# RMSNorm statistics moved into the residual projections of a hybrid decoder, and the first matmul group behind a norm split into eight waits

## The chip, the cores and the metric

The kernel runs on the 8 cores of one Trainium2 chip. Every core runs the same program on its own prompt of 2048 tokens and its own 16 of the 128 sample sequences (4 tokens each). No core waits for another. The metric is the device time in microseconds of the slowest core.

## The reference, cut to what matters

The model has two layers of width 1024. Each layer has three sub-layers, each of which begins with an RMSNorm and ends with a residual projection; a last RMSNorm gives the output.

```python
def rmsnorm(x, g):
    y = x * lax.rsqrt(jnp.mean(x * x, axis=-1, keepdims=True) + EPS)
    return y * g

# one layer
h = rmsnorm(x, g_mix)
z = h @ w_in                       # 8192 columns: mixers A to D and four gates
m = g_a * y_a + g_b * y_b + g_c * y_c + g_d * y_d
x = x + m @ w_mix_out
q = rmsnorm(x, g_xattn) @ w_q
o = ...                            # 4 heads over 256 memory tokens
x = x + o @ w_xo
up = causal_dwconv(rmsnorm(x, g_ffn) @ w_up, ...)   # 2 x 2816 columns, width 3
x = x + (silu(fa) * fb) @ w_down
```

## The kernel before, in words

**Layout.** Activations are transposed: features lie on the 128 partitions, in 8 chunks of 128, and tokens on the free axis. XT [128, 8, 512] is the residual stream in float32, HB the normed input of the next matmuls in bfloat16, SQ a scratch of squares. The weights are the stationary operand of every large matmul and are streamed from memory for every tile, as bfloat16, through five slots of 8 KB per partition (`load_w`, L305), by DMAs on the POOL queue.

**Loops.** A core goes through five token tiles one after the other: three of 512 prompt tokens, and two of 288 (256 prompt tokens and 8 sample sequences of 4 tokens). For each tile it runs both layers, and then the final norm. Within a layer the order is norm1, mixers A, B, C, D, merge, mixer projection (`mixout`), attention norm, q, attention, attention output (`xo`), FFN norm, up projection with convolution, down projection.

**Order of the work.** The program is a list of operations per engine (`Prog`), each engine executes its list in order, and waits are derived from named regions that an operation reads and writes: `x0` to `x7` for the chunks of XT, `hb0` to `hb7` for those of HB, `sq` for SQ as a whole, `ps0` to `ps7` for the PSUM banks. `next_ps` hands out the eight banks in turn. `mm` (L292, its matmuls at L299) puts a whole accumulation group into PE's list as one operation, and so gives it one set of waits ahead of its first matmul.

**The norm** (`rmsnorm`, L415). ACT squares all of XT (8 chunks in one instruction, L417). PE multiplies the eight chunks of squares by a matrix of ones over 1024, into one bank, which leaves the mean square on every partition (L419, recorded at L299). ACT takes Ln (L420) and Exp with a factor of -0.5 (L421). DVE writes HB chunk by chunk (L428), or the output in the final norm (L433). The first group that reads HB names all of `hb0` to `hb7` among its reads: `zmm` (L484) in mixer A and for q, and the same lines in the up projection (L821).

**The residual projection** (`proj_residual`, L712) is used for `mixout`, `xo` and `down`. It has eight output chunks. For each, PE runs a group of 8 matmuls (22 in `down`), and DVE adds the bank to the chunk of XT (L721). Its own code has no operation of ACT.

**Other lines in the rows below.** L441 is a Square of one chunk into SQ, part of the LayerNorm statistics of the mixers. The merge (L686 to L710) alternates groups of four matmuls on a mixer's output (YIN) with groups of eight on HB for the gates, whose weights (w_in) are loaded by units of four gate chunks.

Of the kernel before, what the change touches and what calls it, by code (L numbers as in the profile page):

```python
# [8 lines left out]
AF = mybir.ActivationFunctionType  # L9
# [141 lines left out]
EPS = 1e-6  # L151
# [36 lines left out]
def build_program(tile_sel=None, nlayers=NL):  # L188
# [52 lines left out]
    with st:  # L241
# [3 lines left out]
        XT = sb("XT", [128, 8, NT])  # L245
        HB = sb("HB", [128, 8, NT], BF16)
        SQ = sb("SQ", [128, 8, NT], BF16)
        PPt = sb("PP", [128, NPP])
        IDENT = sb("IDENT", [128, 128])
        ONES = sb("ONES", [128, 3, 128], BF16)  # L250
# [13 lines left out]
        STAT = [sb(f"STAT{i}", [128, NT]) for i in range(2)]  # L264
# [9 lines left out]
        PS = [st.enter_context(nc.psum_tensor(f"PS{i}", [128, 512], F32)) for i in range(8)]  # L274

        P = Prog(nc)
        cnt = dict(ps=0, slot=0, gs=0, scr=0)

        def R(name, n):
            return [f"{name}{i}" for i in range(n)]  # L280

        def next_ps():
            b = cnt["ps"] % 8
            cnt["ps"] += 1
            return b

        def next_gs():
            b = cnt["gs"] % 4
# [3 lines left out]
        def mm(ps_ap, pairs, reads, psreg):  # L292
            pairs = list(pairs)

            def fn(e):
                n = len(pairs)
                ins = None
                for i, (l, r) in enumerate(pairs):
                    ins = e.matmul(ps_ap, l, r, start=(i == 0), stop=(i == n - 1))  # L299
                return ins  # L300
            P.op("pe", fn, reads=reads, writes=[psreg])
# [112 lines left out]

        def rmsnorm(tc, gname, l, out_bf=True, out_fn=None):  # L415
            N = tc.N
            P.op("act", lambda e: e.activation(SQ[:, :, 0:N], XT[:, :, 0:N], AF.Square), reads=R("x", 8), writes=["sq"])  # L417
            pb = next_ps()
            mm(PS[pb][:, 0:N], [(ONES[:, 0, :], SQ[:, c, 0:N]) for c in range(8)], reads=["sq", "ones"], psreg=f"ps{pb}")  # L419
            P.op("act", lambda e: e.activation(STAT[0][:, 0:N], PS[pb][:, 0:N], AF.Ln, bias=EPS), reads=[f"ps{pb}"], writes=["stat0"])  # L420
            P.op("act", lambda e: e.activation(STAT[0][:, 0:N], STAT[0][:, 0:N], AF.Exp, scale=-0.5), reads=["stat0"], writes=["stat0"])  # L421
            for c in range(8):
                if l is None:
                    g = PPt[:, NL * PPL + c: NL * PPL + c + 1]
                else:
                    g = ppc(l, gname, c)
                if out_fn is None:
                    P.op("dve", lambda e, c=c, g=g: e.scalar_tensor_tensor(out=HB[:, c, 0:N], in0=XT[:, c, 0:N], scalar=g,  # L428
                                                                           in1=STAT[0][:, 0:N], op0=ALU.mult, op1=ALU.mult),
                         reads=[f"x{c}", "stat0", "pp"], writes=[f"hb{c}"])  # L430
                else:
                    oap, oreg = out_fn(c)
                    P.op("dve", lambda e, c=c, g=g, oap=oap: e.scalar_tensor_tensor(out=oap, in0=XT[:, c, 0:N], scalar=g,  # L433
                                                                                    in1=STAT[0][:, 0:N], op0=ALU.mult, op1=ALU.mult),
                         reads=[f"x{c}", "stat0", "pp"], writes=[oreg])
# [44 lines left out]
        def layer(tc, l):  # L480
# [2 lines left out]

            def zmm(wv, wr, jj):  # L484
                pb = next_ps()
                mm(PS[pb][:, 0:N], [(wv[:, kc, jj * 128:(jj + 1) * 128], HB[:, kc, 0:N]) for kc in range(8)],
                   reads=[wr] + R("hb", 8), psreg=f"ps{pb}")
                return pb

            def win_unit(u):  # L490
# [220 lines left out]

            def proj_residual(w_l, src_fn, src_regs, nk):  # L712
                ncol = 512 if nk == 8 else 128
                for u in range(1024 // ncol):
                    wv, wr = load_w(wsrc(w_l, u * ncol, ncol), nk, ncol)
                    for jj in range(ncol // 128):
                        o = u * (ncol // 128) + jj
                        pb = next_ps()
                        mm(PS[pb][:, 0:N], [(wv[:, kc, jj * 128:(jj + 1) * 128], src_fn(kc)) for kc in range(nk)],
                           reads=[wr] + src_regs, psreg=f"ps{pb}")  # L720
                        P.op("dve", lambda e, pb=pb, o=o: e.tensor_tensor(out=XT[:, o, 0:N], in0=XT[:, o, 0:N], in1=PS[pb][:, 0:N], op=ALU.add),  # L721
                             reads=[f"ps{pb}", f"x{o}"], writes=[f"x{o}"])

            P.tag = "mixout"
            proj_residual(w_mix[l], lambda kc: MB[:, kc, 0:N], R("mb", 8), 8)
# [81 lines left out]
            for u in range(11):  # L807
                s = cnt["slot"] % NSLOT
                cnt["slot"] += 1
                wv = WS[s][:, 0:4096].rearrange("p (k a n) -> p k a n", k=8, a=2)  # L810
                src = w_up[l].rearrange("(k p) (a n) -> p k a n", p=128, a=2)[:, :, :, u * 256:(u + 1) * 256]
                for a_ in range(2):
                    P.dma("pool", lambda e, wv=wv, src=src, a_=a_: e.dma_start(out=wv[:, :, a_, :], in_=src[:, :, a_, :]),  # L813
                          key=f"w{s}", writes=[f"ws{s}"])
                wr = f"ws{s}"
                conv_regs = {}
                for jj in range(2):
                    for a in range(2):
                        j = a * 22 + 2 * u + jj
                        pb = next_ps()  # L820
                        mm(PS[pb][:, 0:N], [(wv[:, kc, a, jj * 128:(jj + 1) * 128], HB[:, kc, 0:N]) for kc in range(8)],  # L821
                           reads=[wr] + R("hb", 8), psreg=f"ps{pb}")
                        r = cnt["scr"] % 4
                        cnt["scr"] += 1
                        P.op("act", lambda e, r=r, pb=pb, j=j: e.activation(flat(tc, 1, r), PS[pb][:, 0:N], AF.Identity,  # L825
                                                                            bias=ppc(l, "ffn_conv_b", j), scale=ppc(l, "ffn_conv_w", j * 3 + 2)),
                             reads=[f"ps{pb}", "pp"], writes=[sq_(1, r)])
                        for sg in segs:
                            T = sg.T
                            if sg.kind == "p":  # L830
                                hsrc, hreg = HF[:, l, j, :], f"hf{l}"
                            else:
                                hsrc, hreg = HFS[:, j, sg.s0:sg.s0 + sg.S, :], "hfs"
                            P.op("act", lambda e, r=r, hsrc=hsrc, sg=sg: e.copy(ext(sg, 0, r, 2, 0, 2), hsrc), reads=[hreg], writes=[sq_(0, r)])  # L834
                            P.op("act", lambda e, r=r, pb=pb, sg=sg, T=T: e.copy(ext(sg, 0, r, 2, 2, 2 + T), fseg(sg, PS[pb][:, 0:N])), reads=[f"ps{pb}"], writes=[sq_(0, r)])  # L835
                            P.op("act", lambda e, r=r, hsrc=hsrc, sg=sg, T=T: e.copy(hsrc, ext(sg, 0, r, 2, T, T + 2)), reads=[sq_(0, r)], writes=[hreg])
                        for k in range(2):
                            wk = ppc(l, "ffn_conv_w", j * 3 + k)
                            for sg in segs:
                                T = sg.T  # L840
                                P.op("dve", lambda e, r=r, wk=wk, k=k, sg=sg, T=T: e.scalar_tensor_tensor(out=fseg(sg, flat(tc, 1, r)), in0=ext(sg, 0, r, 2, k, k + T),  # L841
                                                                                                             scalar=wk, in1=fseg(sg, flat(tc, 1, r)),
                                                                                                             op0=ALU.mult, op1=ALU.add),
                                     reads=[sq_(0, r), sq_(1, r), "pp"], writes=[sq_(1, r)])
                        conv_regs[(jj, a)] = r
                    ra, rb = conv_regs[(jj, 0)], conv_regs[(jj, 1)]
                    g = next_gs()
                    P.op("act", lambda e, ra=ra, g=g: e.activation(GS[g][:, 0:N], flat(tc, 1, ra), AF.Silu), reads=[sq_(1, ra)], writes=[f"gs{g}"])
                    fa, fr = fin_ap(2 * u + jj)
                    P.op("dve", lambda e, rb=rb, g=g, fa=fa: e.tensor_tensor(out=fa, in0=GS[g][:, 0:N], in1=flat(tc, 1, rb), op=ALU.mult),  # L850
                         reads=[f"gs{g}", sq_(1, rb)], writes=[fr])
# [147 lines left out]
```

How the kernel before makes its waits and increments, by code:

```python
                def body(eng):  # L122
                    for i, o in enumerate(self.ops[engname]):
                        for t in o["waits"]:
                            s, v = resolve(t)
                            eng.wait_ge(s, v)
                        if o["kind"] == "w":
                            continue
                        inst = o["fn"](eng)
                        if o["kind"] == "d":
                            inst.then_inc(dsems[o["key"]], 16)
                        elif o["signal"]:
                            s, v = resolve(("e", engname, i))
                            inst.then_inc(s, 1)
```

## Time and profile before

| What | Value |
|---|---|
| Median of the runs | 5514.03 us (2 runs, 5376.23 and 5651.83) |
| Profiled execution | 5356.1 us |
| Its span on the slowest core | 5354.5 us |
| Spans of the eight cores | 5291.7 to 5354.5 us |
| PE busy | 3339.6 us, 62% |
| DVE busy | 2022.4 us, 38% |
| ACT busy | 1737.0 us, 32% |
| POOL busy | 842.8 us, 16% |
| Read from HBM | 991.74 MB, 189 GB/s |

The span runs from the first to the last instruction of the slowest core. A busy share is an average over the span, and says nothing of a single stage. A row of a stage gives the stretch in us from the span's start, its length, the busy time (and number of instructions) of PE, PE's weight loads, DVE, ACT and POOL, the granted share of PE's clock, the mean busy share of the 16 DMA engines, and GB/s. In a row of a timeline the idle time in brackets is that of the engine just before the instruction, with what released it. PE's ends are modelled: a burst of matmuls ends a little after the next could have begun.

### The profile page before, as it was taken

How to read it: one execution, taken by the hardware profiler on the slowest of the kernel's cores; microseconds unless marked ns; L12 is line 12 of the kernel's file. 1: busy time of each engine (PE TensorE's matmuls, PEld its weight loads, DVE VectorE, ACT ScalarE, POOL GpSimd, SP SyncE). 2: the span in 40 equal slices, each digit the busy share in tenths (PEclk: the TensorE clock that was granted, in tenths of full speed). 3: DMA queues.
4: the chain of work that ended last, by engine and by line, in shares of the span. 5: the costliest groups of instructions: out<-in, count | busy, mean ns of one | idle time of the engine just before them, and what ended most of it. 6: DMA issues, size and time to landing. Idle time of an engine off the chain costs nothing.

```text
span 5354.5 us, 56698 instructions; the slowest of 8 cores (5291.7 to 5354.5 us)
## 1 busy us (share of the span) xinstructions
PE 3339.6 (62%) x17557; PEld 1725.0 (32%) x17752; DVE 2022.4 (38%) x3635; ACT 1737.0 (32%) x4160; POOL 842.8 (16%) x682
## 2 busy tenths in 40 slices
PE   3787777767687876788777753555264335453545
PEld 1333333323233322333333332333143224332333
DVE  2336334614462454336234612252234313341225
ACT  1324332623263243325231621152114321251125
POOL 2101201120122012101201120023012200130011
PEclk7888888888898988889888876777587767677677
DMA  8677758866796767677657879897879699999999
GB/s 149 87 107 87 77 78 114 92 101 86 103 105 81 100 88 100 87 110 90 77 82 103 98 91 60 128 144 81 59 109 156 81 65 117 131 97 69 100 133 107
DMA packets 890471, 526.02 MB, mean 98 GB/s; under 512 B 389312, under 2 KB 853824, under 8 KB 889792
## 3 DMA queue, kind: packets, MB, share of 16 engines
q0 software_dynamic: 723088, 487.89, 74.5%
q1 hardware_dynamic: 167088, 34.49, 6.5%
q8 instruction: 149, 2.44, 0.2%
q14 instruction: 146, 1.20, 0.1%
HBM read 991.74 MB, written 18.44 MB: 189 GB/s over the span
## 4 chain that ended last, share of the span: by engine, by line
PE 39%; DMA 19%; ACT 15%; DVE 14%; issue 7%; SPq 4%; another core or an unknown queue 1%; ACTq 0%; POOL 0%; DVEq 0%; POOLq 0%
PE PS L299 39%; DMA WS<-w_in 8%; DVE S L841 4%; SPq L461 3%; ACT S L835 2%; DVE HB L428 2%; ACT S L825 2%; ACT SQ L417 2%; DMA S<-cvN 2%; DVE GS L749 2%; DMA WS<-w_xo 2%; DMA S<-st_b 2%; DMA WS<-w_mv 1%; DVE S L662 1%
## 5 line engine op out<-in xcount | busy, mean ns | idle before, releaser
L299 PE MATMUL PS<-HB,WS 128*128 128x512 bf16 (+1 forms) x9159 | 1920.8, 368 | 724.1 <-DVE HB L428 211.3
L299 PEld LDWEIGHTS PS<-HB,WS 128*128 128x128 bf16 x9280 | 959.8, 105 | 1646.0 <-issue 881.5
L299 PE MATMUL PS<-S,WS 128*128 128x512 bf16 (+3 forms) x4224 | 733.0, 335 | 411.2 <-DVE S L850 180.2
L841 DVE SCALAR_TENSOR_TENSOR S<-S,PP 128x256 f32<-128x256 f32 (+1 forms) x1232 | 654.6, 532 | 200.3 <-ACT S L835 108.7
L299 PEld LDWEIGHTS PS<-S,WS 128*128 128x128 bf16 x4264 | 395.6, 102 | 748.4 <-issue 469.0
L307 POOL DMA_DIRECT2D WS<-w_in x160 | 141.1, 882 | 1932.3 <-PE PS L299 1919.6
L697 ACT ACTIVATE GS<-PS 128x512 f32<-128x512 f32 (+1 forms) x320 | 167.1, 523 | 695.4 <-PE PS L299 675.7
L417 ACT ACTIVATE SQ<-XT 128x4096 bf16<-128x4096 f32 (+1 forms) x35 | 105.7, 3019 | 845.3 <-DVE XT L721 753.7
L299 PE MATMUL PS<-SQ,ONES 128*128 128x512 bf16 (+1 forms) x432 | 152.0, 522 | 359.1 <-ACT SQ L417 241.5
L813 POOL DMA_DIRECT2D WS<-w_up x220 | 192.5, 886 | 959.3 <-PE PS L299 888.0
L721 DVE TENSOR_TENSOR XT<-XT,PS 128x512 f32<-128x512 f32 (+1 forms) x240 | 142.7, 595 | 507.1 <-PE PS L299 507.1
L825 ACT ACTIVATE S<-PS,PP 128x512 f32<-128x512 f32 (+1 forms) x440 | 304.7, 692 | 80.9 <-PE PS L299 80.4
L543 POOL TENSOR_TENSOR WS<-IDENT,PP 128x3968 bf16<-128x3968 f32 x40 | 272.1, 6817 | 288.0 <-PE PS L299 286.6
L299 PE MATMUL PS<-YIN,WS 128*128 128x512 bf16 (+1 forms) x1266 | 304.2, 365 | 4.7 <-DVE S L700 4.0
L703 DVE TENSOR_TENSOR GS<-PS,GS 128x512 f32<-128x512 f32 (+1 forms) x240 | 143.5, 598 | 405.4 <-ACT GS L697 222.0
L835 ACT COPY S<-PS 128x256 f32<-128x256 f32 (+1 forms) x616 | 253.8, 412 | 55.1 <-ACT S L834 2.4
L428 DVE SCALAR_TENSOR_TENSOR HB<-XT,PP,STAT 128x512 bf16<-128x512 f32 (+1 forms) x240 | 146.0, 680 | 303.0 <-ACT STAT L421 303.0
L447 DVE TENSOR_TENSOR STAT<-PS,STAT 128x512 f32<-128x512 f32 (+1 forms) x20 | 12.0, 598 | 551.5 <-PE PS L299 551.5
L307 POOL DMA_DIRECT2D WS<-w_down x80 | 107.4, 1342 | 606.3 <-PE PS L299 606.3
L299 PEld LDWEIGHTS PS<-SQ,ONES 128*128 128x128 bf16 x440 | 54.0, 131 | 441.3 <-issue 431.0
L299 PEld LDWEIGHTS PS<-YIN,WS 128*128 128x128 bf16 x1280 | 134.4, 105 | 124.9 <-issue 18.7
L749 DVE RECIPROCAL GS<-PS 128x512 f32<-128x512 f32 (+1 forms) x40 | 108.4, 2710 | 163.7 <-PE PS L299 163.7
(123 smaller groups left out, 2517.8 us busy)
## 6 DMA issues: line engine op xcount, KB each, us to landing
WS<-w_in POOLq DMA_DIRECT2D x160, 1024.0 KB, 16.0
WS<-w_up POOLq DMA_DIRECT2D x220, 512.0 KB, 11.7
WS<-w_down POOLq DMA_DIRECT2D x80, 704.0 KB, 10.1
WS<-w_mix_out POOLq DMA_DIRECT2D x20, 1024.0 KB, 22.5
WS<-w_q POOLq DMA_DIRECT2D x20, 1024.0 KB, 12.2
WS<-w_xo POOLq DMA_DIRECT2D x20, 1024.0 KB, 19.6
S<-ckT POOLq DMA_DIRECT2D x32, 512.0 KB, 8.1
S<-cvN POOLq DMA_DIRECT2D x32, 512.0 KB, 11.0
```

The lines of the kernel that those rows point to most:

```text
L299: ins = e.matmul(ps_ap, l, r, start=(i == 0), stop=(i == n - 1))
L307: P.dma("pool", lambda e: e.dma_start(out=view, in_=src_ap), key=f"w{s}", writes=[f"ws{s}"])
L417: P.op("act", lambda e: e.activation(SQ[:, :, 0:N], XT[:, :, 0:N], AF.Square), reads=R("x", 8), writes=["sq"])
L428: P.op("dve", lambda e, c=c, g=g: e.scalar_tensor_tensor(out=HB[:, c, 0:N], in0=XT[:, c, 0:N], scalar=g, in1=STAT[0][:, 0:N], op0=ALU.mult ...
L461: P.dma("sp", lambda e, c=c, sg=sg: e.dma_start(out=ext(sg, blk, c, H, 0, H), in_=st_d_ap[l, :, c, sg.s0:sg.s0 + sg.S, :]), key=f"in_S{blk ...
L543: P.op("pool", lambda e, dw=dw, wofs=wofs: e.tensor_tensor(out=dw, in0=IDENT[:, :].unsqueeze(1).broadcast_to([128, 31, 128]), in1=PPt[:, w ...
L697: P.op("act", lambda e, pg=pg, g=g: e.activation(GS[g][:, 0:N], PS[pg][:, 0:N], AF.Sigmoid), reads=[f"ps{pg}"], writes=[f"gs{g}"])
L749: P.op("dve", lambda e, pd=pd, g=g, n=n: e.reciprocal(GS[g][:, 0:n], PS[pd][:, 0:n]), reads=[f"ps{pd}"], writes=[f"gs{g}"])
L813: P.dma("pool", lambda e, wv=wv, src=src, a_=a_: e.dma_start(out=wv[:, :, a_, :], in_=src[:, :, a_, :]), key=f"w{s}", writes=[f"ws{s}"])
L825: P.op("act", lambda e, r=r, pb=pb, j=j: e.activation(flat(tc, 1, r), PS[pb][:, 0:N], AF.Identity, bias=ppc(l, "ffn_conv_b", j), scale=ppc ...
L835: P.op("act", lambda e, r=r, pb=pb, sg=sg, T=T: e.copy(ext(sg, 0, r, 2, 2, 2 + T), fseg(sg, PS[pb][:, 0:N])), reads=[f"ps{pb}"], writes=[s ...
L841: P.op("dve", lambda e, r=r, wk=wk, k=k, sg=sg, T=T: e.scalar_tensor_tensor(out=fseg(sg, flat(tc, 1, r)), in0=ext(sg, 0, r, 2, k, k + T), ...
```

## The change

A projection now also makes the statistics of the norm that follows it. For each output chunk, after DVE's add, ACT squares that chunk, and PE multiplies the squares by the ones matrix, into a bank that is held for the whole projection. The norm takes that bank if there is one, and goes on with Ln; only the norm at the head of each tile still squares XT by itself. The first group that reads HB after a norm is entered as eight operations of one matmul each, and each waits for its own chunk of HB alone.

```diff
+        held = set()
+        state = dict(pending_stat=None, fresh_hb=False)
         def next_ps():
...
+        def hb_mm(ps_ap, lhs_fn, wr, psreg):
+            N_ = ps_ap.shape[-1]
+            if state["fresh_hb"]:
+                state["fresh_hb"] = False
+                for kc in range(8):
+                    P.op("pe", lambda e, kc=kc: e.matmul(ps_ap, lhs_fn(kc), HB[:, kc, 0:N_], start=(kc == 0), stop=(kc == 7)),
+                         reads=[wr, f"hb{kc}"], writes=[psreg])
+            else:
+                mm(ps_ap, [(lhs_fn(kc), HB[:, kc, 0:N_]) for kc in range(8)], reads=[wr] + R("hb", 8), psreg=psreg)
...
         def rmsnorm(tc, gname, l, out_bf=True, out_fn=None):
             N = tc.N
-            P.op("act", lambda e: e.activation(SQ[:, :, 0:N], XT[:, :, 0:N], AF.Square), reads=R("x", 8), writes=["sq"])
-            pb = next_ps()
-            mm(PS[pb][:, 0:N], [(ONES[:, 0, :], SQ[:, c, 0:N]) for c in range(8)], reads=["sq", "ones"], psreg=f"ps{pb}")
+            if state["pending_stat"] is not None:
+                pb = state["pending_stat"]
+                state["pending_stat"] = None
+                held.discard(pb)
+            else:
...
+            state["fresh_hb"] = out_fn is None
...
             def proj_residual(w_l, src_fn, src_regs, nk):
                 ncol = 512 if nk == 8 else 128
+                pstat = next_ps()
+                held.add(pstat)
                 for u in range(1024 // ncol):
...
                         P.op("dve", lambda e, pb=pb, o=o: e.tensor_tensor(out=XT[:, o, 0:N], in0=XT[:, o, 0:N], in1=PS[pb][:, 0:N], op=ALU.add),
                              reads=[f"ps{pb}", f"x{o}"], writes=[f"x{o}"])
+                        P.op("act", lambda e, o=o: e.activation(SQ[:, o, 0:N], XT[:, o, 0:N], AF.Square),
+                             reads=[f"x{o}"], writes=[f"sq{o}"] + (["sq"] if o == 0 else []))
+                        P.op("pe", lambda e, o=o, pstat=pstat: e.matmul(PS[pstat][:, 0:N], ONES[:, 0, :], SQ[:, o, 0:N], start=(o == 0), stop=(o == 7)),
+                             reads=[f"sq{o}", "ones"], writes=[f"ps{pstat}"])
+                state["pending_stat"] = pstat
```

`next_ps` passes over a held bank. `zmm` and the up projection call `hb_mm` in place of `mm`.

## Rows read from the trace of the kernel before

**Rows 1.** The page, its head: span and number of instructions.
```profile
span 5354.5 us, 56698 instructions; the slowest of 8 cores (5291.7 to 5354.5 us)
```

**Rows 2.** The page, part 4: the chain that ended last, by engine.
```profile
PE 39%; DMA 19%; ACT 15%; DVE 14%; issue 7%; SPq 4%; another core or an unknown queue 1%; ACTq 0%; POOL 0%; DVEq 0%; POOLq 0%
```

**Rows 3.** Stages of tile 1, layer 1: mixer projection, norm, down projection.
```profile
1858.00:1873.80 15.80, 15.59 (x63) 6.59 (x64) 4.83 (x8) 0.00 (x0) 0.87 (x1) 0.89 1.14 164
1873.80:1890.40 16.60, 3.60 (x9) 1.02 (x8) 6.08 (x9) 6.12 (x4) 1.75 (x2) 0.66 1.04 154
...
2058.00:2096.10 38.10, 37.93 (x169) 16.81 (x170) 4.82 (x7) 0.00 (x0) 15.12 (x7) 0.97 0.98 112
```

**Rows 4.** Timeline of that norm: start, duration, engine, line, operation, count, idle before.
```profile
1867.83 5.99 PE L299 MATMUL PS<-MB,WS 128*128 128x512 bf16 x27
...
1873.93 0.69 DVE L721 TENSOR_TENSOR XT<-XT,PS 128x512 f32<-128x512 f32 x1 [1.04 <-PE PS L299]
...
1874.71 3.62 ACT L417 ACTIVATE SQ<-XT 128x4096 bf16<-128x4096 f32 x1 [18.28 <-DVE XT L721]
...
1878.58 3.57 PE L299 MATMUL PS<-SQ,ONES 128*128 128x512 bf16 x8 [4.76 <-ACT SQ L417]
...
1884.96 5.39 DVE L428 SCALAR_TENSOR_TENSOR HB<-XT,PP,STAT 128x512 bf16<-128x512 f32 x8 [10.34 <-ACT STAT L421]
...
1890.49 1.86 PE L299 MATMUL PS<-HB,WS 128*128 128x512 bf16 x4 [8.34 <-DVE HB L428]
```

**Rows 5.** Timeline of PE in tile 1: one group of eight matmuls.
```profile
1368.69 1.89 PE L299 MATMUL PS<-HB,WS 128*128 128x512 bf16 x8
```

**Rows 6.** Groups by form, whole span: count, busy us, mean ns, idle before.
```profile
L299 PE MATMUL PS<-SQ,ONES 128*128 128x288 bf16 x176 | 39.5, 393 | 119.8 <-ACT SQ L417 81.7 <-ACT SQ L441 38.1
...
L441 ACT ACTIVATE SQ<-S 128x512 bf16<-128x512 f32 x48 | 30.2, 629 | 4.7 <-ACT SQ L440 0.4
L417 ACT ACTIVATE SQ<-XT 128x2304 bf16<-128x2304 f32 x14 | 29.7, 2122 | 264.4 <-DVE XT L721 229.1 <-DMA XT<-xsT 35.3
...
L441 ACT ACTIVATE SQ<-S 128x288 bf16<-128x288 f32 x32 | 14.2, 443 | 2.9
```

**Rows 7.** Adds of seven projections (tiles 1, 3, 4): durations, first and last start.
```profile
L721 DVE TENSOR_TENSOR XT<-XT,PS x8: 686/688/689, 1861.3 to 1873.9; 128x512 f32<-128x512 f32 x8
L721 DVE TENSOR_TENSOR XT<-XT,PS x8: 686/689/689, 1933.4 to 1945.9; 128x512 f32<-128x512 f32 x8
L721 DVE TENSOR_TENSOR XT<-XT,PS x8: 686/689/690, 2063.0 to 2096.2; 128x512 f32<-128x512 f32 x8
L721 DVE TENSOR_TENSOR XT<-XT,PS x8: 453/455/455, 3415.4 to 3422.3; 128x288 f32<-128x288 f32 x8
L721 DVE TENSOR_TENSOR XT<-XT,PS x8: 453/454/455, 3507.9 to 3516.8; 128x288 f32<-128x288 f32 x8
L721 DVE TENSOR_TENSOR XT<-XT,PS x8: 453/455/455, 3640.8 to 3664.5; 128x288 f32<-128x288 f32 x8
L721 DVE TENSOR_TENSOR XT<-XT,PS x8: 453/454/456, 5317.8 to 5337.2; 128x288 f32<-128x288 f32 x8
```

**Rows 8.** Timeline of PE in tile 3's up projection: one group of eight.
```profile
3562.00 1.14 PE L299 MATMUL PS<-HB,WS 128*128 128x288 bf16 x8 [1.03 <-ACT S L835]
```

**Rows 9.** The chain in tile 3's attention output: start, us, what.
```profile
3489.21 23.31 DMA WS<-w_xo
...
3512.65 4.09 PE PS L299 x32
```

**Rows 10.** The stretch of rows 8 as a stage; columns as in rows 3.
```profile
3541.00:3615.00 74.00, 43.61 (x256) 25.31 (x256) 53.53 (x142) 60.03 (x237) 12.32 (x12) 0.88 1.28 137
```

**Rows 11.** Timeline of PE in a merge of tile 3; columns as in rows 4.
```profile
3901.65 0.65 PE L299 MATMUL PS<-YIN,WS 128*128 128x288 bf16 x4
3907.81 2.08 PE L299 MATMUL PS<-HB,WS 128*128 128x288 bf16 x8 [5.51 <-DMA WS<-w_in]
3909.68 1.17 PE L299 MATMUL PS<-YIN,WS 128*128 128x288 bf16 x4
```

More of the change, by code:

```diff
@@ L280, in R @@
             return [f"{name}{i}" for i in range(n)]
+        held = set()
+        state = dict(pending_stat=None, fresh_hb=False)
         def next_ps():
-            b = cnt["ps"] % 8
-            cnt["ps"] += 1
-            return b
+            while True:
+                b = cnt["ps"] % 8
+                cnt["ps"] += 1
+                if b not in held:
+                    return b
+        def hb_mm(ps_ap, lhs_fn, wr, psreg):
[7 more added lines that the diff above has]
+                mm(ps_ap, [(lhs_fn(kc), HB[:, kc, 0:N_]) for kc in range(8)], reads=[wr] + R("hb", 8), psreg=psreg)
         def next_gs():
@@ L416, in rmsnorm @@
             N = tc.N
-            P.op("act", lambda e: e.activation(SQ[:, :, 0:N], XT[:, :, 0:N], AF.Square), reads=R("x", 8), writes=["sq"])
-            pb = next_ps()
-            mm(PS[pb][:, 0:N], [(ONES[:, 0, :], SQ[:, c, 0:N]) for c in range(8)], reads=["sq", "ones"], psreg=f"ps{pb}")
-            P.op("act", lambda e: e.activation(STAT[0][:, 0:N], PS[pb][:, 0:N], AF.Ln, bias=EPS), reads=[f"ps{pb}"], writes=["stat0"])
+            if state["pending_stat"] is not None:
[3 more added lines that the diff above has]
+            else:
+                P.op("act", lambda e: e.activation(SQ[:, :, 0:N], XT[:, :, 0:N], AF.Square), reads=R("x", 8), writes=["sq"] + R("sq", 8))
+                pb = next_ps()
+                mm(PS[pb][:, 0:N], [(ONES[:, 0, :], SQ[:, c, 0:N]) for c in range(8)], reads=["sq", "ones"], psreg=f"ps{pb}")
+            state["fresh_hb"] = out_fn is None
+            P.op("act", lambda e, pb=pb: e.activation(STAT[0][:, 0:N], PS[pb][:, 0:N], AF.Ln, bias=EPS), reads=[f"ps{pb}"], writes=["stat0"])
             P.op("act", lambda e: e.activation(STAT[0][:, 0:N], STAT[0][:, 0:N], AF.Exp, scale=-0.5), reads=["stat0"], writes=["stat0"])
@@ L485, in zmm @@
                 pb = next_ps()
-                mm(PS[pb][:, 0:N], [(wv[:, kc, jj * 128:(jj + 1) * 128], HB[:, kc, 0:N]) for kc in range(8)],
-                   reads=[wr] + R("hb", 8), psreg=f"ps{pb}")
+                hb_mm(PS[pb][:, 0:N], lambda kc: wv[:, kc, jj * 128:(jj + 1) * 128], wr, f"ps{pb}")
                 return pb
@@ L820, in layer @@
                         pb = next_ps()
-                        mm(PS[pb][:, 0:N], [(wv[:, kc, a, jj * 128:(jj + 1) * 128], HB[:, kc, 0:N]) for kc in range(8)],
-                           reads=[wr] + R("hb", 8), psreg=f"ps{pb}")
+                        hb_mm(PS[pb][:, 0:N], lambda kc, wv=wv, a=a, jj=jj: wv[:, kc, a, jj * 128:(jj + 1) * 128], wr, f"ps{pb}")
                         r = cnt["scr"] % 4
```

## The prediction

> **What bounds the kernel now.** I read the page first. The span is 5354.5 us on the slowest core, 1.6 us less than the profiled execution's 5356.1 us [rows 1], and the chain that ended last gives PE 39%, DMA 19%, ACT 15%, DVE 14% [rows 2]. No engine is saturated: the chain hops between engines, so a hand-over that gets longer or shorter is paid in full unless something else is late at that place.
>
> Next the stages. In layer 1 of tile 1, the mixer's residual projection takes 15.8 us with PE busy for 15.59; the RMSNorm behind it takes 16.6 us with PE busy for 3.60 and the granted clock down at 0.66 [rows 3]. So the projection is a PE stage without holes, and the norm is a hole. The timeline of that hole [rows 4] is one chain: last add at 1873.93 (0.69 us), Square of all 4096 columns (3.62), eight matmuls against the ones matrix (3.57), Ln and Exp, eight multiplies that make HB (5.39 together), and only then, at 1890.49, PE's next matmul, which waited for the eighth. Nothing else runs beneath it. A core passes 35 such norms: per tile norm1, attention and FFN in each of two layers, and the final one. Thirty stand behind a residual projection, 18 of them in the three tiles of 512 columns, 12 in the two of 288. Also 30 feed an HB matmul, 18 and 12 again (all but the five final ones).
>
> **What the change adds.** PE runs its list in order. In each projection the statistic matmul of chunk o now stands right behind group o, and ahead of group o+1. It needs Square(o), which needs add(o), which needs group o's last matmul. So the adds, which today run beside the next group, come onto PE's path, with a Square behind each. The interval between two groups, 512 columns: burst of eight matmuls 1.89 [rows 5], to the add 0.11 (1873.82, the end of the mix burst, to 1873.93 [rows 4]), add 0.69, to Square 0.09, Square of 512 columns 0.63 [rows 6], Square's end to the first ones matmul 0.25 (1878.33 to 1878.58 [rows 4]), and one statistic matmul 0.22 (one pitch: the interval today over eight). Sum 3.88 us; seven intervals 27.2 us. Today the seven take 12.6 us in the mixer projection and 12.5 in the attention output (first add to last add [rows 7]); the down projection's take 33.2. Its burst is 33.2/7 = 4.74, plus the 0.16 by which a burst outlasts its pitch (1.89 less 1.73), 4.90; with the same 1.99 us of hand-over 6.89, seven of them 48.2.
>
> At 288 columns: burst 1.14 [rows 8], add 0.455 [rows 7], Square 0.44 [rows 6], the same hand-overs (0.11, 0.09, 0.25) and 0.12 for the statistic matmul: 2.6 us, seven 18.2. Today 6.9 in the mixer projection, 8.9 in the attention output, where PE also waits for the second half of the weights [rows 7, 9], and 19.4 to 23.7 (I take 22) in the down projection. The down burst is 22 x 0.123 + 0.16 = 2.87, an interval 4.33, seven 30.3.
>
> The clock is the first unknown: PE would be busy half the time, in bursts of one to two microseconds. The nearest stretch is the up projection at 288 columns, 8 matmuls in 1.14 us behind an idle 1.03 [rows 8], where over 74 us PE is busy 59% and the granted clock is 0.88 [rows 10]. With levels of 1.2 and 2.4 GHz that is 24% of the time at the lower one. 24% of 27.2 us is 6.5 us, about 1.2 intervals of 3.88 + 1.7; each costs one more burst, 8 x 0.21 = 1.7, so 2 us per 512-column projection of eight matmuls per group; likewise 1 us at 288. Ends: nothing, and every burst at 1.2 GHz (seven times 1.7, 11.8 us; 6.9 us at 288). I take 2 and 1, since those rows have the same rhythm. For the down projection I take none, by its own row of today (0.97 [rows 3]); its far end, 7 x 22 x 0.21 = 32 us each, stays outside the range.
>
> Cost: mix 6 x (27.2 + 2 - 12.6) = 100; attention output 6 x (27.2 + 2 - 12.5) = 100; down 6 x 15.0 = 90; at 288 columns 4 x (18.2 + 1 - 6.9) = 49, 4 x (18.2 + 1 - 8.9) = 41, 4 x (30.3 - 22) = 33. Together 413 us. The weight loads behind a stall only come earlier relative to PE; the one place where that is worth something, the late half of the attention-output weights, is in the 8.9 already.
>
> **What it removes.** In the thirty norms behind a projection, Square shrinks on the path from 3.62 to 0.63 (2.12 to 0.44 at 288 [rows 6]): 3.0 and 1.7 us. Of eight statistic matmuls seven leave the norm: seven eighths of 3.57 us are 3.1 [rows 4], of which I count 3.0, since a lone matmul shows its whole drain; at 288 columns 7 x 39.5/176 = 1.57 [rows 6], of which I count 1.5. So 18 x 6.0 = 108 and 12 x 3.2 = 38.
>
> The split of the first HB group: today it starts after the eighth multiply, at the low clock, four matmuls in 1.86 us [rows 4], a pitch of 0.41 to 0.43. With a wait per chunk seven of the eight run beneath the multiplies, which come every 0.67 us. At best that saves 7 x 0.43 = 3.0 us; if the spread-out matmuls leave PE at the low clock, the next group pays part of it back, and 1.3 stays. I take 2.2, and 1.3 at 288 (0.8 to 1.7): 18 x 2.2 = 40 and 12 x 1.3 = 16. The norm at the head of a tile has this part alone, and is among the thirty.
>
> ACT's and DVE's additions are otherwise off the path: 240 small Squares follow the adds on an ACT that is idle in these stages (18.28 us before the big Square [rows 4]). The eight-way split of Square and the held PSUM bank cost nothing else: a group's bank is drained before PE goes on anyway. No DMA and no queue's order changes.
>
> **Sum.** 413 - 146 - 56 = 211 us. On the profiled execution's 5356: **5567 us**, 3.9% slower. That execution stands 20 us below the lower of the two runs shown and 158 below their median; the forecast is for a run like it.
>
> Here a rule speaks the other way. [Rows 7] show the overlap that exists today: one add per 1.8 us, beside the next group. The Trainium skill, Perfetto Trace Analysis, section Matmuls, says that independent groups should rotate through PSUM banks, so that the evacuation of one overlaps the matmuls of the next. The changed code still rotates banks, so by that rule the intervals would stay what they are, and the time would be the 5192 us of the first rival. What the rule leaves out is the dependent matmul between two independent groups.
>
> **Rivals.**
> 1. *The statistic matmul holds nobody up (faster).* If PE went on with group o+1 while chunk o's Square is outstanding, each interval would grow by one matmul only: 7 x 0.22 x 18 + 7 x 0.12 x 12 = 38 us, against gains of 202: 5356 - 164 = 5192 us. The point that decides: per 512-column projection the gains are 8.2 us, so the change pays if an interval grows by less than 8.2/7 = 1.17 us; I have 1.99 + 0.16 without the clock. Against it: in a merge PE stood idle for 5.51 us for one gate load, while behind that group stood matmuls of the same kind as those it had just finished, on weights already there, and it did not touch them until afterwards [rows 11]. The Trainium skill, TensorE: Matmul & The Clock Gate, Part 2, says that only weight loads are pulled ahead and matmuls keep program order; the trace agrees by those 5.51 us. Chance 5%.
> 2. *The clock falls and stays down in the short projections.* Every burst of the mixer and attention-output projections at 1.2 GHz: 12 x 9.8 + 8 x 5.9 = 165 more, 5732 us. For it: the eight ones matmuls run at about half rate after an idle 4.76 us [rows 4]. Against it: [rows 10]. Chance 12%.
> 3. *The 288-column tiles hide their share.* Loads end waits there: one for the attention-output weights took 23.31 us [rows 9]. If all of their 69 us net (123 less 38 and 16) were absorbed, 5498 us. Against it: PE's mixer burst there has no hole. Chance 10%.
> 4. *The split saves nothing*, the other 56 us are lost: 5623 us. Against it: the matmul at 1890.49 is released by the multiplies and by nothing else [rows 4]. Chance 9%.
>
> **How the numbers follow.** The forecast has the remaining 64%. Its own ends: no clock loss and the split at its best, 211 - 32 - 19 = 160, 5516 us; up to 5650 with half of rival 2. The range takes in rivals 3 and 4, rival 2 up to its price, and rival 3 with part of the low ends: 5470 to 5735. A measurement of this kernel can tell about 2%, here 107 us, from no change. Faster by more: rival 1, 5%. Within: half of rival 3 with low ends, and some hidden time that I don't see, 9%. Slower: 86%.
>
> **What would show it.** In the changed trace: first add to last add 27 to 29 us in the 512-column mixer projection, 48 in the down projection, 18 to 19 at 288; PE idle about 1.76 us ahead of each statistic matmul, released by the new Square; one statistic matmul between the last burst and Ln; the first HB matmul soon after the first multiply; the granted clock of the mixer projection below today's 0.89 [rows 3], around 0.85. The forecast is wrong if the adds still come every 1.8 us, if the clock there sits near 0.5, or if a wait for weights shrinks by as much as the stalls grow.

## The result, and the profile after

The changed kernel is slower: the ratio to the kernel before is **1.0499, 95% interval 1.0435 to 1.0563**. Its profiled execution took 5641.33 us, against 5356.1 before. The median over its eleven runs is 5858.81 us (5627.91 to 5935.99), and over ten of before 5553.33; in eight of those eleven the cores of one die or of both had a lower granted clock than in the rest, and the ratio leaves such runs out.

The page of the changed kernel, span and chain by engine [rows 1, 2]:

```profile
span 5639.8 us, 57241 instructions; the slowest of 8 cores (5560.0 to 5639.8 us)
...
PE 41%; DMA 19%; ACT 14%; DVE 14%; issue 7%; SPq 3%; ACTq 1%; DVEq 0%; POOL 0%; POOLq 0%
```

The shares hardly moved, so the page alone does not tell where 285 us went. The stages do. First the mixer projection, the norm behind it and the down projection of tile 1, layer 1 (the first two and the last row of [rows 3]); the last two rows are the mixer projection and the attention output of tile 3:

```profile
1945.50:1979.20 33.70, 21.28 (x71) 7.28 (x69) 5.49 (x8) 4.40 (x7) 1.11 (x2) 0.80 0.80 117
1979.20:1989.20 10.00, 4.87 (x10) 0.98 (x11) 5.41 (x9) 3.14 (x4) 1.52 (x2) 0.70 0.80 107
2164.00:2214.80 50.80, 38.32 (x172) 16.58 (x170) 5.51 (x8) 4.41 (x7) 20.05 (x8) 1.00 0.75 84
3574.30:3602.10 27.80, 17.36 (x71) 9.02 (x71) 4.29 (x10) 3.10 (x7) 2.51 (x5) 0.55 0.96 152
3677.00:3704.80 27.80, 18.29 (x71) 9.33 (x71) 3.64 (x8) 3.10 (x7) 1.82 (x3) 0.50 1.23 145
```

The norm fell from 16.6 us to 10.0; the projection ahead of it grew from 15.8 to 33.7, and PE is now idle in a third of it. This projection is at the slow end of its kind: over the twelve mixer and attention-output projections of 512 columns, on all eight cores, the granted clock between first and last add lies between 0.81 and 1.00 (mean 0.95), and the seven intervals between 26.4 and 30.1 us. The adds, first and last start as in [rows 7] without its last row, show the same in every projection:

```profile
L743 DVE TENSOR_TENSOR XT<-XT,PS x8: 687/689/689, 1948.5 to 1978.5; 128x512 f32<-128x512 f32 x8
L743 DVE TENSOR_TENSOR XT<-XT,PS x8: 687/689/689, 2029.7 to 2057.6; 128x512 f32<-128x512 f32 x8
L743 DVE TENSOR_TENSOR XT<-XT,PS x8: 686/689/689, 2166.5 to 2214.1; 128x512 f32<-128x512 f32 x8
L743 DVE TENSOR_TENSOR XT<-XT,PS x8: 453/455/455, 3576.7 to 3601.7; 128x288 f32<-128x288 f32 x8
L743 DVE TENSOR_TENSOR XT<-XT,PS x8: 453/455/455, 3679.4 to 3704.3; 128x288 f32<-128x288 f32 x8
L743 DVE TENSOR_TENSOR XT<-XT,PS x8: 453/454/455, 3823.5 to 3853.2; 128x288 f32<-128x288 f32 x8
```

And PE's timeline at the end of that mixer projection (start, duration, operation, idle before) shows what holds it:

```profile
1972.55 0.38 PE L747 MATMUL PS<-SQ,ONES 128*128 128x512 bf16 x1 [1.66 <-ACT SQ L745]
1972.77 1.89 PE L314 MATMUL PS<-MB,WS 128*128 128x512 bf16 x8
1976.32 0.38 PE L747 MATMUL PS<-SQ,ONES 128*128 128x512 bf16 x1 [1.66 <-ACT SQ L745]
1976.53 1.89 PE L314 MATMUL PS<-MB,WS 128*128 128x512 bf16 x8
1980.08 0.38 PE L747 MATMUL PS<-SQ,ONES 128*128 128x512 bf16 x1 [1.66 <-ACT SQ L745]
1984.16 5.22 PE L297 MATMUL PS<-HB,WS 128*128 128x512 bf16 x8 [3.70 <-DVE HB L449]
```

Ahead of each statistic matmul PE is idle for 1.66 us, released by the new Square, and the interval is 3.77 us (1972.55 to 1976.32). The last row is the split group: its eight matmuls run beside the multiplies. In the whole span PE waited 240 times for that Square:

```profile
PE PS L747 <- ACT SQ L745: 359.7, 240, 2.0
```

At 288 columns the interval is longer than its hand-overs explain. The timeline of tile 3's mixer projection:

```profile
3595.08 0.44 ACT L745 ACTIVATE SQ<-XT 128x288 bf16<-128x288 f32 x1 [3.12 <-DVE XT L743]
3595.67 0.40 PE L747 MATMUL PS<-SQ,ONES 128*128 128x288 bf16 x1 [1.24 <-ACT SQ L745]
3595.86 2.12 PE L314 MATMUL PS<-MB,WS 128*128 128x288 bf16 x8
3598.09 0.45 DVE L743 TENSOR_TENSOR XT<-XT,PS 128x288 f32<-128x288 f32 x1 [3.11 <-PE PS L314]
```

The burst of eight takes 2.12 us, not 1.14 [rows 8], and the granted clock of these two stages is 0.55 and 0.50: PE ran at the lower of its two levels, 1.2 GHz, nearly throughout.

### The profile page after: what moved, and what is told of

Its sections match the earlier page's. It is cut to its first block, busy times and chain, and to the rows that moved or that the text cites. A ratio compares the mean times of both kernels' runs of the same rounds, so it can differ in the third digit from the quotient of the medians.

```text
span 5639.8 us, 57241 instructions; the slowest of 8 cores (5560.0 to 5639.8 us)
## 1 busy us (share of the span) xinstructions
PE 3474.1 (62%) x17752; PEld 1726.4 (31%) x17752; DVE 2043.5 (36%) x3635; ACT 1780.1 (32%) x4370; POOL 843.4 (15%) x682
## 4 chain that ended last, share of the span: by engine, by line
PE 41%; DMA 19%; ACT 14%; DVE 14%; issue 7%; SPq 3%; ACTq 1%; DVEq 0%; POOL 0%; POOLq 0%
PE PS L314 37%; DMA WS<-w_in 9%; DVE S L867 4%; DVE XT L743 3%; DMA S<-st_b 3%; ACT SQ L745 2%; SPq L482 2%; PE PS L297 2%; ACT S L861 2%; ACT S L851 2%; DMA S<-cvN 2%; DVE GS L776 2%; PE PS L747 2%; DMA WS<-w_xo 1%; DMA S<-st_a 1%
## 5 line engine op out<-in xcount | busy, mean ns | idle before, releaser
L314 PE MATMUL PS<-HB,WS 128*128 128x512 bf16 (+1 forms) x9040 | 1861.6, 365 | 500.7 <-DMA WS<-w_in 185.8
L314 PEld LDWEIGHTS PS<-HB,WS 128*128 128x128 bf16 x9040 | 931.2, 104 | 1376.7 <-issue 631.0
L314 PE MATMUL PS<-S,WS 128*128 128x512 bf16 (+3 forms) x4264 | 789.8, 345 | 422.1 <-DVE S L876 178.4
L745 ACT ACTIVATE SQ<-XT 128x512 bf16<-128x512 f32 (+1 forms) x240 | 133.1, 554 | 1077.0 <-DVE XT L743 1077.0
L747 PE MATMUL PS<-SQ,ONES 128*128 128x512 bf16 (+1 forms) x240 | 90.6, 377 | 359.7 <-ACT SQ L745 359.7
L449 DVE SCALAR_TENSOR_TENSOR HB<-XT,PP,STAT 128x512 bf16<-128x512 f32 (+1 forms) x240 | 160.3, 740 | 180.8 <-ACT STAT L442 180.8
L314 PE MATMUL PS<-SQ,ONES 128*128 128x512 bf16 (+1 forms) x200 | 73.5, 547 | 242.9 <-ACT SQ L437 127.0
L297 PE MATMUL PS<-HB,WS 128*128 128x512 bf16 (+1 forms) x240 | 121.9, 508 | 118.9 <-DVE HB L449 106.9
L314 PE MATMUL PS<-MB,WS 128*128 128x512 bf16 (+1 forms) x640 | 167.6, 421 | 24.1 <-DVE MB L729 24.1
```

The costliest lines, as they stand in the source:

```text
L297: P.op("pe", lambda e, kc=kc: e.matmul(ps_ap, lhs_fn(kc), HB[:, kc, 0:N_], start=(kc == 0), stop=(kc == 7)), reads=[wr, f"hb{kc}"], writes ...
L745: P.op("act", lambda e, o=o: e.activation(SQ[:, o, 0:N], XT[:, o, 0:N], AF.Square), reads=[f"x{o}"], writes=[f"sq{o}"] + (["sq"] if o == 0 ...
L747: P.op("pe", lambda e, o=o, pstat=pstat: e.matmul(PS[pstat][:, 0:N], ONES[:, 0, :], SQ[:, o, 0:N], start=(o == 0), stop=(o == 7)), reads=[ ...
```

## The experiments

My theory: PE waits in list order for each Square; the rest is the two gains in the norm and the clock. The rivals: the split costs or saves nothing; Squares or single matmuls slow the projection by themselves; the extra at 288 columns is not the clock. Every edit is shown against the changed kernel. Where stages are compared, a number is the mean of the eight cores, worked out from each trace: *adds* from the start of a projection's first add to the end of its last, *norm* from there to the first matmul of the second group on HB, *rest* everything else, each summed over the span. At a tile's end a norm so counted holds the final norm and the first norm of the next tile, and in the last tile it goes to the end of the span. A ratio is always to the kernel before on the same chip; the stages of the experiments are compared with the control's even where the chip is another one.

**Control: both kernels on one chip.** No edit.

> The kernel before, profiled once more beside the others, so that stages can be compared on one chip. Theory: in the experiments so far the stretch from the first norm to the mixer projection in the 288-column tiles took 54 to 78 us more in all than in the first profile, with and without the change; if that belongs to the chip, this run shows it too, with first to last add as in the first profile. Rival (it belongs to the split or to the statistics): it is 1126 us for the four layers of these tiles again, as in the first profile.

> The changed kernel, profiled once more beside the kernel before on one chip. Theory: first to last add 265 us more in all at 512 columns and 168 more at 288, norms 148 and 47 less, as in its first profile, whatever the stages between do; about 240 us in all.

| us, mean of cores | before | changed | difference |
|---|---|---|---|
| adds, 18 projections of 512 columns | 360.3 | 625.1 | +264.8 |
| adds, 12 projections of 288 columns | 157.6 | 324.2 | +166.6 |
| norms, 512 columns | 404.5 | 255.0 | -149.5 |
| norms, 288 columns | 181.5 | 132.7 | -48.8 |
| rest | 4301.7 | 4335.2 | +33.5 |
| span | 5405.6 | 5672.2 | +266.6 |

The adds and norms repeat the first pair within 3 us (+265.2, +167.9, -148.3, -46.6). The stretch from norm1 to the mixer projection in the 288-column layers goes with the chip more than with the kernel: it is 1126 us in the first profile of the kernel before and 1182 in this one, 1180 to 1204 in all runs on the control's chip and on that of the split, the statistics and the two lags, and 1124 to 1144 in all runs on the chip of the last experiments.

**The split alone.**

```diff
-                pstat = next_ps()
-                held.add(pstat)
...
-                        P.op("act", lambda e, o=o: e.activation(SQ[:, o, 0:N], XT[:, o, 0:N], AF.Square), ...)
-                        P.op("pe", lambda e, o=o, pstat=pstat: e.matmul(PS[pstat][:, 0:N], ONES[:, 0, :], SQ[:, o, 0:N], ...), ...)
-                state["pending_stat"] = pstat
```

> The kernel before with the split of the first HB group alone; the projections and the statistics are as before. Theory (the holes in the projections make the loss, and the split is a gain of its own): about 56 us less than before, 5300 us, ratio 0.990; the first HB matmul starts some 0.2 us after the first multiply. Rival (the split saves nothing, because the eight spread matmuls leave PE at the low clock and the next groups pay it back): 5350 us, ratio 1.00. Rival (the split itself is what makes the changed kernel's merges later): ratio above 1.00.

Ratio 0.9866 (0.9774 to 0.9958). It is a gain of its own, though smaller than the 2% that a measurement of this kernel can tell by itself. Its norms are 53.7 and 18.7 us below the control's. The timeline of one norm:

```profile
1872.67 5.39 DVE L449 SCALAR_TENSOR_TENSOR HB<-XT,PP,STAT 128x512 bf16<-128x512 f32 x8 [10.34 <-ACT STAT L442]
1873.57 5.22 PE L297 MATMUL PS<-HB,WS 128*128 128x512 bf16 x8 [3.70 <-DVE HB L449]
1878.59 5.71 PE L314 MATMUL PS<-HB,WS 128*128 128x512 bf16 x20
```

The first matmul starts 0.90 us after the multiplies (0.75 us of the first multiply and a hand-over), and the second group 0.53 us after the eighth multiply ended, where in [rows 4] the first group only began there.

**The statistics alone.**

```diff
-            state["fresh_hb"] = out_fn is None
```

> The changed kernel without the split: statistics inside the projections, the first HB group waits for all eight chunks again. Theory: the whole loss is in this half, so the time is that of the changed kernel plus the split's 56 us, about 5690 us, ratio to before 1.06; the intervals between adds are those of the changed kernel (27 to 31 us for seven at 512 columns, 25.4 at 288). Rival (the split brings nothing or costs): the same as the changed kernel or below it, ratio 1.05 or less.

Ratio 1.0595 (1.0504 to 1.0686): the whole loss is in this half. Adds +256.7 and +166.2 against the control; norms only -98.7 and -30.2. (Here and below, the first of two such numbers is for 512 columns, the second for 288.)

**Statistic matmuls two groups later, and all eight at the end.** The same helper, with a lag L of 2 or 8:

```diff
+                def stat_mm(o):
+                    P.op("pe", lambda e: e.matmul(PS[pstat][:, 0:N], ONES[:, 0, :], SQ[:, o, 0:N], start=(o == 0), stop=(o == 7)),
+                         reads=[f"sq{o}", "ones"], writes=[f"ps{pstat}"])
...
                         mm(PS[pb][:, 0:N], ...)
+                        if o >= L:
+                            stat_mm(o - L)
...
-                        P.op("pe", lambda e, o=o, pstat=pstat: e.matmul(PS[pstat][:, 0:N], ONES[:, 0, :], SQ[:, o, 0:N], start=(o == 0), stop=(o == 7)),
-                             reads=[f"sq{o}", "ones"], writes=[f"ps{pstat}"])
+                for o in range(8 - L, 8):
+                    stat_mm(o)
```

> The changed kernel with each statistic matmul put two groups later in PE's list (statistic of chunk o behind group o+2, the last two at the end); Squares, adds, bank and split as in the changed kernel. Theory (PE waits in order for the Square): the intervals fall back to today's plus one statistic matmul, seven of them to about 14 us at 512 columns, 34.7 in the down projection and 8 at 288, and the gains of the norms remain: 5356 - 202 + 38 = about 5190 us, ratio 0.97. Rival (the Squares on ACT, or the extra single matmuls with their weight loads, slow the projection by themselves): near the changed kernel, ratio 1.03 to 1.05.

> The changed kernel with all eight statistic matmuls behind the last group of the projection; Squares chunk by chunk as in the changed kernel. Theory: intervals exactly today's (12.6, 33.2 and 6.9 us for seven), the norm keeps its eight statistic matmuls, but of the Square only the last chunk's 0.63 us is on the path: 18 x 3.0 + 12 x 1.7 = 74 us for the Square and 56 for the split, 5226 us, ratio 0.976; slower than the kernel with a lag of two by the 50 to 70 us of the statistic matmuls. Rival (Squares beside the groups slow the adds or the matmuls): above 0.99.

Ratios 0.9810 (0.9712 to 0.9908) and 0.9752 (0.9647 to 0.9856). Same adds, same Squares, same number of matmuls; only the place of the statistic in PE's list differs from the changed kernel. With a lag of two the adds are 21.0 and 16.3 us above the control's; with eight, 1.0 above and 0.8 below. At 512 columns the 21.0 are the price of the five statistic matmuls per projection that then stand ahead of its last group (seven intervals of the down projection went from 33.24 to 34.32 us). At 288 columns 9 of the 16.3 lie in the down projections, whose seven intervals vary between 19 and 37 us in the control too. The rival (Squares or single matmuls by themselves) is out.

One expectation fell: the lag of eight was to be slower by the statistic matmuls. Its timeline shows why it isn't:

```profile
1859.33 1.67 PE L738 MATMUL PS<-SQ,ONES 128*128 128x512 bf16 x7
1859.60 0.69 DVE L750 TENSOR_TENSOR XT<-XT,PS 128x512 f32<-128x512 f32 x1 [1.04 <-PE PS L314]
1860.38 0.63 ACT L752 ACTIVATE SQ<-XT 128x512 bf16<-128x512 f32 x1 [1.10 <-DVE XT L750]
1861.15 0.38 PE L738 MATMUL PS<-SQ,ONES 128*128 128x512 bf16 x1 [0.15 <-ACT SQ L752]
```

Seven of the eight run in 1.67 us beneath the last add and the last Square, which the eighth has to wait for anyway. That the ratio met the expected 0.976 all the same is luck: the norms gained 126.3 and 45.1 us, together 171 and not 130, while by the ratio the whole kernel gained about 135; some 36 went elsewhere. Which of the two lags is faster the ratios don't tell, since their intervals overlap. The lag of two also missed its 0.97; a part of the reason came out below.

**Work for PE in the holes at 288 columns.** Added to the changed kernel, ahead of the statistic matmul:

```diff
+                pfill = next_ps()
+                held.add(pfill)
...
+                        if N == 288 and nk == 8:
+                            mm(PS[pfill][:, 0:N], [(ONES[:, 1, :], HB[:, kc, 0:N]) for kc in range(6)], reads=["ones"] + R("hb", 8), psreg=f"ps{pfill}")
...
+                held.discard(pfill)
```

> The changed kernel with six matmuls on the ones matrix added behind each group of the mixer projection and the attention output in the 288-column tiles, ahead of the statistic matmul; they write a bank that nobody reads and depend on nothing new, so they run while PE waits for the Square. Theory (the 288-column intervals are 3.6 us and not 2.6 because PE runs at 1.2 GHz there): with that work in the hole the clock goes up, eight matmuls take 1.14 and not 2.1 us, seven intervals about 18 to 19 us and not 25.4, 8 x 6.5 = about 50 us less than the changed kernel, ratio to before about 1.04. Rival (the hand-overs or the Squares are longer at 288 columns, or PE is the bound there): the added matmuls cost their own time, 6 x 0.12 to 0.24 us in each interval, up to 80 us more, ratio 1.06.

Ratio 1.0398 (1.0304 to 1.0491). The adds at 288 columns fell by 55.6 us against the changed kernel on the same chip (166.6 to 111.0 above the control). The timeline in tile 3's mixer projection, and that stage as a row:

```profile
3634.00 0.28 PE L751 MATMUL PS<-SQ,ONES 128*128 128x288 bf16 x1 [0.51 <-ACT SQ L747]
3634.12 1.14 PE L314 MATMUL PS<-MB,WS 128*128 128x288 bf16 x8
3635.10 0.90 PE L314 MATMUL PS<-HB,ONES 128*128 128x288 bf16 x6
3636.51 0.28 PE L751 MATMUL PS<-SQ,ONES 128*128 128x288 bf16 x1 [0.51 <-ACT SQ L747]
```

```profile
3620.50:3640.90 20.40, 15.75 (x119) 11.06 (x119) 4.48 (x10) 3.10 (x7) 2.69 (x5) 1.00 1.11 175
```

More work, less time: the granted clock is 1.00, the burst 1.14 us, the interval 2.51 (3634.00 to 3636.51). The extra at 288 columns was the clock.

**The lag of eight without the split.** As above, without `state["fresh_hb"] = out_fn is None`.

> The kernel with all eight statistic matmuls behind the last group, without the split of the first HB group. Theory (split and statistics add up): slower than with the split by what the split was worth alone, about 50 us; ratio to before 0.985. Rival (behind the earlier statistics the split brings nothing, since the multiplies are then the bound): ratio 0.975 as with the split.

No interval came of these runs; the lowest is 5354.97 us, against 5409.11 for the kernel before on that chip, 0.990. Its norms are 76.7 and 26.1 us below the control's, with the split (other chip) 126.3 and 45.1. The split stays worth its price behind the earlier statistics.

**POOL's builds and the multiplies.** Behind the down projections the gain was smaller than elsewhere: in the kernel with the statistics alone 4 us per 512-column norm, 6 behind the two short projections. The timeline of the changed kernel, tile 1 and tile 3:

```profile
1705.13 6.82 POOL L563 TENSOR_TENSOR WS<-IDENT,PP 128x3968 bf16<-128x3968 f32 x1
1709.82 7.32 DVE L449 SCALAR_TENSOR_TENSOR HB<-XT,PP,STAT 128x512 bf16<-128x512 f32 x8 [4.04 <-ACT STAT L442]
...
3844.68 20.59 POOL L563 TENSOR_TENSOR WS<-IDENT,PP 128x3968 bf16<-128x3968 f32 x3 [2.96 <-PE PS L314]
3853.19 0.46 DVE L743 TENSOR_TENSOR XT<-XT,PS 128x288 f32<-128x288 f32 x1 [3.88 <-PE PS L314]
3857.03 11.14 DVE L449 SCALAR_TENSOR_TENSOR HB<-XT,PP,STAT 128x288 bf16<-128x288 f32 x8 [3.39 <-ACT STAT L442]
```

The eight multiplies take 7.32 and 11.14 us where they take 5.39 and 3.53 elsewhere, and go on when POOL's build of the convolution's diagonals ends (1711.95, 3865.27); the add beside it is not touched. At 288 columns this is not new. The kernel before, at the same place in tile 3:

```profile
3655.68 20.38 POOL L543 TENSOR_TENSOR WS<-IDENT,PP 128x3968 bf16<-128x3968 f32 x3 [2.77 <-PE PS L299]
...
3671.62 7.76 DVE L428 SCALAR_TENSOR_TENSOR HB<-XT,PP,STAT 128x288 bf16<-128x288 f32 x8 [6.63 <-ACT STAT L421]
```

Behind the down projections its eight multiplies take 5.4 to 5.7 us at 512 columns, nearly undisturbed, but 5.0 to 11.4 at 288; the change made them 7.32 everywhere at 512 and 11.1 nearly everywhere at 288. To test whether the builds hold them, the builds wait for the norm's last multiply:

```diff
-                     reads=["ident", "pp"], writes=[f"ws{sl_}"])
+                     reads=["ident", "pp", "hb7"], writes=[f"ws{sl_}"])
```

> The changed kernel with the same wait on POOL's builds and nothing else. Theory: the multiplies behind the down projections fall to 5.4 and 3.5 us, 34 us less than the changed kernel, ratio to before 1.043. Rival: unchanged multiplies, ratio 1.05 or above.

> The kernel with all eight statistic matmuls behind the last group, and POOL's four diagonal builds of mixer A (6.8 us each) made to wait for the last multiply of the norm that precedes them. Theory (DVE's multiplies stand still while POOL's build runs beside them): the eight multiplies behind the down projections come back from 7.3 to 5.4 us at 512 columns and from about 11 to 3.5 at 288, some 6 x 1.9 + 3 x 7.6 = 34 us less than the same kernel without the wait, ratio to before 0.97. Rival (the long multiplies have another cause, and the later builds delay mixer A's convolutions): the multiplies stay long or the convolutions start later by more, and the time is that of the kernel without the wait or above it.

> The kernel with all eight statistic matmuls behind the last group once more, beside the one whose builds wait, so that the two are compared on one chip. Theory: ratio to before 0.975 as in its first timing, and about 0.6% above the kernel whose builds wait.

No intervals came of these three. On their chip the lowest run of the kernel before is 5384.34 us; the lowest of the others are 5624.11 for the changed kernel with the wait, 5172.89 for the lag of eight with it, 5271.49 without. Lowest over lowest that is 1.045 for the changed kernel with the wait, 0.961 for the lag of eight with it and 0.979 without, where 1.043, 0.97 and 0.975 were expected. The changed kernel's norms are 10.8 and 19.6 us shorter with the wait than in the control, near the 34 expected; those of the lag of eight 36.8 and 20.3. The rival, that the later builds hold up mixer A, is not settled: at 512 columns the stretch from norm1 to the mixer projection is 1573 us with the wait and 1560 without, but single cores lie between 1529 and 1613. In the lag of eight without the wait, the multiplies behind a 512-column down projection had taken 11.39 us, because the earlier norm falls into the middle of the builds, and with the wait 5.39:

```profile
1588.77 20.38 POOL L563 TENSOR_TENSOR WS<-IDENT,PP 128x3968 bf16<-128x3968 f32 x3 [3.49 <-PE PS L314]
...
1602.95 11.39 DVE L449 SCALAR_TENSOR_TENSOR HB<-XT,PP,STAT 128x512 bf16<-128x512 f32 x8 [4.04 <-ACT STAT L442]
```

```profile
1631.23 5.39 DVE L449 SCALAR_TENSOR_TENSOR HB<-XT,PP,STAT 128x512 bf16<-128x512 f32 x8 [4.04 <-ACT STAT L442]
1632.12 5.22 PE L297 MATMUL PS<-HB,WS 128*128 128x512 bf16 x8 [3.69 <-DVE HB L449]
1636.89 6.81 POOL L563 TENSOR_TENSOR WS<-IDENT,PP 128x3968 bf16<-128x3968 f32 x1 [23.32 <-DVE HB L449]
```

The first fence is the lag of eight, the second the same with the wait. The Trainium skill, SBUF — State Buffer, section Who interferes with whom, says that a DVE instruction with two SBUF inputs contends with a GpSimd instruction that reads SBUF, and that one with at most one SBUF input, outside the two-port modes, does not. The trace agrees: the multiplies read XT and STAT and stand still until the build ends, the add reads one of its inputs from PSUM and takes its 0.46 us.

This is also a part of what the lag of two missed: its multiplies behind the 512-column down projections took 10.96 us, and its 512-column norms gained 126.2 us and not the changed kernel's 149.5. Those 23 us are less than half of the some 60 between 0.97 and 0.9810; the others are not accounted for.

**The version that beats both.** The lag of eight with the wait, in more rounds:

> The kernel with all eight statistic matmuls behind the last group and POOL's diagonal builds behind the norm's last multiply, timed in more rounds for an interval. Theory: about 1% below the kernel without the wait on POOL, ratio to before 0.965, interval clear of 0.98. Rival (its two earlier low times were chance): 0.975 or above.

Ratio **0.9638 (0.9594 to 0.9681)**, as expected. A part of this is not owed to the statistics: the builds hold the multiplies of the kernel before too, by some 15 us per core (its 288-column norms behind the down projections), and that kernel with the wait alone was not run.

## Why the prediction was right and wrong

**Right: the mechanism and the sign.** PE's list order put the add, the Square and three hand-overs between any two groups. Moving the statistic matmul in PE's list, and nothing else, turned 1.0499 into 0.9752 (on another chip). The first rival (it holds nobody up) is out, with the bank rotation on which it rested; so are the rivals that the split saves nothing and that the 288-column tiles hide their share. The profiled execution's 5641 us lies in the range, 285 us above that of before for the 211 forecast.

**Wrong: what the number was tied to.** The step reads "the forecast is for a run like it", the profiled execution at 5356 us. The median of all runs, 5858.81 us, is outside 5470 to 5735. I had two runs of before, 275 us apart, and bounded the costs of the change alone; the spread between executions was no term of the range. By the ratio the forecast was 1.039, below the interval.

**Where the sum was off.** In the first pair of profiles, mean of the cores, the changed kernel's span is 276 us longer, for 211 forecast. The adds are 433 us longer for 413: 265 for 290 at 512 columns, 168 for 123 at 288, so that two errors partly offset each other. The norms give 195 us for 202. The remaining 38 us lie in the stages between, to which the prediction gave nothing; that is more than the adds' net 20, and its cause stays open (33.5 in the control pair, see below).

**Wrong: the clock at 288 columns.** The step reads "I take 2 and 1, since those rows have the same rhythm". The up projection's rows [rows 8, 10] had a granted clock of 0.88 in a rhythm that looked alike, and the new one got 0.50 to 0.55. Seven intervals measure 25.0 us, not 19.2: for eight projections 8 x 5.8 = 46 us too little. The far end that the prediction gave for this term, every burst at 1.2 GHz for 6.9 us each, was the true one there. At 512 columns the reverse: seven intervals average 27.4 us over the twelve short projections (the adds of the first changed profile, 167.3 and 169.7 us for six each, less the last add's 0.69), not 29.2; the clock costs 1.0 us there above seven times 3.77, not 2, and the down projection's stage stands at 1.00. So one rival came half true: all of it at 288, next to nothing at 512. Why the clock fell at the one size and mostly stayed at the other is open.

**Right within a few us: the hand-overs.** Interval 3.77 for 3.88 at 512 columns, seven down intervals 47.6 for 48.2 and 29.7 for 30.3. The difference is the hand-over from Square to matmul: 0.14 us for one chunk (1861.01 to 1861.15 with the lag of eight), not the 0.25 of the large Square.

**Mis-sized: the norm.** Square and statistics were to give 146 us; the kernel with them alone gives 98.7 + 30.2 = 129. Behind the short projections it is 6.1 us for the 6.0 forecast; behind the down projections of 512 columns it is 4, because the earlier multiplies meet POOL's builds and take 7.32 us for 5.5. At 288 columns 30 came for 38; there they take 11.1 for some 8.5, held already before. "No DMA and no queue's order changes" was true and beside the point: what changed was which instruction of another engine lies beside which. The split was to give 56 and gives 72 in the norms, of which later stages may take some back: from the second group on HB to the next first add, attention and the up projection at 512 columns are 1.5 and 8.5 us longer with the split alone, and 5.4 and 4.9 in the control pair. But the up projection is 6.1 longer with the statistics alone too, so that this is not shown to be the split's.

**Open.** The control's rest of +33.5 us holds 9.6 and 17.0 us in the stretch from norm1 to the mixer projection. At 288 columns the other runs on that chip are within 1182 to 1185 and the changed kernel is at 1199, but its single cores lie between 1160 and 1235, and in the first pair the difference is 4.5. At 512 columns the stretch, with the head of the first tile, is 1540.5 and 1559.0 us in two profiles of the kernel before, 1548.2 with the split alone, and 1560 to 1594 in all kernels with the statistics in the projection; I didn't find what makes it so.

## What to carry to other kernels

An operation that depends on a group's result must not stand ahead of the next group in the list of the engine that makes the groups: put it behind work that is ready, and, if the end has to wait for the last result anyway, put all of it there. Price a hole in TensorE's work twice, once as idle time and once at the lower clock, unless a row of the same matmul size and the same holes shows the clock. When a chain becomes shorter, look at what its later part now runs beside, on engines that the edit never touched.

## What the runs showed of the hardware

With holes of 1.24 us behind bursts of eight 288-column matmuls, PE stood at 0.50 to 0.55 of its clock through the two projections shown, and six more matmuls per hole brought it to 1.00 and saved 56 us net. At 512 columns, bursts of 1.89 us with holes of 1.66 ran at 0.81 to 1.00, mean 0.95. And DVE's multiplies, with both inputs in SBUF, stood still beside POOL's tensor_tensor of 6.8 us until it ended (eight of them 7.32 and 11.14 us in the changed kernel for 5.39 and 3.53, and 11.39 at 512 columns with the lag of eight), while adds that read one input from PSUM kept their time.
